# Experts four at a time on quarters of the columns, 32 slots each

## What was changed

Four experts share the 128 columns, 32 slots each, and there are 12 rounds in place of 20 blocks. The first eight rounds hold three fixed experts and one overflow group, the last four two fixed experts and two overflow groups. There are 16 overflow groups of up to 32 tokens. Fixed experts come as before on SyncE's queue, in one transfer per chunk; the overflow groups' come by indirect transfers from GpSimd, whose row numbers lie beyond the bound, and move nothing, for a group without tokens. A fixed chunk is asked for when the one six before it has been used, an overflow chunk when the one four before it has. The tables for the slots come from the host instead of being shifted on VectorE, and the modulation weights from the 22nd tile on are loaded after the overflow weights.

```diff
-HALF = 64
-PAIRS_E = N_EXP // 2
-OVER = 4
-BLOCKS = PAIRS_E + OVER
+MOD_BEFORE = 21
+LANE = 32
+LANES = P // LANE
+ROUNDS = 12
+FULL = 8
+GROUPS_O = 16
+ENOUGH = (S - 1) // LANE
 EXP_CHUNKS = 6
-NW = 10
+NW = EXP_CHUNKS
+OW = 4
+
+
+def experts_of(r):
+    return list(range(3 * r, 3 * r + 3)) if r < FULL else list(range(FULL + 2 * r, FULL + 2 * r + 2))
...
-        EXPERT_CHUNKS = EXP_CHUNKS * BLOCKS
+        EXPERT_CHUNKS = EXP_CHUNKS * ROUNDS
 
         def expert_slot(n):
 
-            s = n % NW
-            if s < RING:
-                whole = ring[:, s, :]
-            elif s < RING + BUFS:
-                whole = SCR[:, (s - RING) * SLOT:(s - RING + 1) * SLOT]
-            else:
-                half = HHF if s < RING + BUFS + 2 else HLF
-                whole = half[:, ((s - RING - BUFS) % 2) * SLOT:((s - RING - BUFS) % 2 + 1) * SLOT]
-            return whole.rearrange("p (e n) -> p e n", e=2)
+            c = n % NW
+            whole = (ring[:, :, :].rearrange("p a n -> p (a n)") if c < 2 else SCR[:, :] if c < 4 else
+                     HHF[:, :] if c == 4 else HLF[:, :])
+            at = 3 * CHUNK * (c % 2 if c < 4 else 0)
+            return whole[:, at:at + 3 * CHUNK].rearrange("p (e n) -> p e n", e=3)
+
+        def over_slot(n):
+
+            s = n % OW
+            if s < 2:
+                return BR[:, s * CHUNK:s * CHUNK + CHUNK]
+            return JUNK[:, :] if s == 2 else TMP[:, :, :].rearrange("p a n -> p (a n)")
+
+        def lane_weights(n):
+
+            W = expert_slot(n)
+            return [W[:, 0, :], W[:, 1, :], W[:, 2, :], over_slot(n)]
 
         def wait_expert_used(eng, n):
 
@@ -503,14 +523,12 @@
             else:
                 eng.wait_ge(moe_used, (EXP_CHUNKS - 1) * b + c + 1)
 
-        def halves(b):
-
-            return 2 if b < BLOCKS - 1 else 1
-
-        def expert_landed(n):
-
-            return n % NW, sum(16 if m < EXP_CHUNKS * PAIRS_E else 16 * halves(m // EXP_CHUNKS)
-                               for m in range(n % NW, n + 1, NW))
+        def wait_landed(eng, n):
+
+            eng.wait_ge(moe_landed[n % NW], 16 * (n // NW + 1))
+            eng.wait_ge(over_landed[n % OW], 16 * (n // OW + 1))
+            if n // EXP_CHUNKS >= FULL:
+                eng.wait_ge(more_landed[n % NW], 16 * (n // NW - FULL + 1))
...
             def load_expert_chunk(n):
 
-                b, c = divmod(n, EXP_CHUNKS)
-                slot, _ = expert_landed(n)
-                if n < RING:
-                    wait_used([m for m in range(plan.n_before_moe) if m % RING == n][-1])
+                r, c = divmod(n, EXP_CHUNKS)
+                if n < 2:
+                    for m in range(n, n + 2):
+                        wait_used([x for x in range(plan.n_before_moe) if x % RING == m][-1])
                 elif n < NW:
                     sp.wait_ge(tile_ready, after_router)
                 else:
                     wait_expert_used(sp, n - NW)
-                if b < PAIRS_E:
-                    sp.dma_start(expert_slot(n), t["w_exp"][2 * b:2 * b + 2, c].rearrange("e p n -> p e n")
-                                 ).then_inc(moe_landed[slot], 16)
-                    return
-                if not experts:
-                    sp.wait_ge(ids_ready, 1)
-                    for j in range(2 * OVER - 1):
-                        experts.append(sp.value_load(IDS[0:1, j:j + 1], min_val=0, max_val=N_EXP - 1))
-                for h in range(halves(b)):
-                    e = experts[2 * (b - PAIRS_E) + h]
-                    sp.dma_start(expert_slot(n)[:, h, :],
-                                 t["w_exp"][bass.ds(e, 1), c].rearrange("e p n -> p (e n)")
-                                 ).then_inc(moe_landed[slot], 16)
+                e = experts_of(r)
+                sp.dma_start(expert_slot(n)[:, 0:len(e), :], t["w_exp"][e[0]:e[-1] + 1, c].rearrange("e p n -> p e n")
+                             ).then_inc(moe_landed[n % NW], 16)
...
+            rows_of = t["w_exp"].rearrange("e c p n -> (e c p) n")
+
+            def load_overflow(n, j, dst, landed_at):
+
+                gp.indirect_dma_start(
+                    out=dst, out_offset=None, in_=rows_of,
+                    in_offset=bass.IndirectOffsetOnAxis(ap=IDS[:, j:j + 1], axis=0),
+                    element_offset=(n % EXP_CHUNKS) * P * CHUNK,
+                    bounds_check=(N_EXP - 1) * EXP_CHUNKS * P + P - 1, oob_is_err=False).then_inc(landed_at, 16)
+
+            def overflow():
+
+                gp.wait_ge(ids_ready, 1)
+                for n in range(EXPERT_CHUNKS):
+                    r = n // EXP_CHUNKS
+                    if n == OW - 1:
+                        gp.wait_ge(gathered, 4)
+                    if n >= OW:
+                        wait_expert_used(gp, n - OW)
+                    load_overflow(n, r, over_slot(n), over_landed[n % OW])
+                    if r >= FULL:
+                        wait_expert_used(gp, n - NW)
+                        load_overflow(n, r + ROUNDS - FULL, expert_slot(n)[:, 2, :], more_landed[n % NW])
+
             gp.wait_ge(tile_ready, plan.tile_at["n_mix"] + 1)
-            for n in range(MOD_TILES):
+            for n in range(MOD_BEFORE):
+                load_mod(0, n)
+            overflow()
+            for n in range(MOD_BEFORE, MOD_TILES):
...
-                    slot, count = expert_landed(n)
-                    pe.wait_ge(moe_landed[slot], count)
-                    W = expert_slot(n)
+                    wait_landed(pe, n)
+                    W = lane_weights(n)
                     for kk in range(2):
                         k = 2 * q + kk
-                        for h in range(halves(b)):
-                            at = (b % 2) * P + h * HALF
-                            mm = pe.matmul(GU[h * HALF:h * HALF + HALF, :], XS[:, (b // 2) % 2, k, at:at + HALF],
-                                           W[:, h, kk * 512:kk * 512 + 512], start=(k == 0), stop=(k == KD - 1))
+                        for h in range(LANES):
+                            at = (b % 2) * P + h * LANE
+                            mm = pe.matmul(GU[h * LANE:h * LANE + LANE, :], XS[:, (b // 2) % 2, k, at:at + LANE],
+                                           W[h][:, kk * 512:kk * 512 + 512], start=(k == 0), stop=(k == KD - 1),
+                                           tile_position=(0, h * LANE))
                     mm.then_inc(moe_used, 1)
...
-                        slot, count = expert_landed(n)
-                        pe.wait_ge(moe_landed[slot], count)
-                    W = expert_slot(n)
+                        wait_landed(pe, n)
+                    W = lane_weights(n)
                     if half and f == FT - 1:
                         mm.then_inc(moe_used, 1)
-                    for h in range(halves(b)):
-                        mm = pe.matmul(YB[half][h * HALF:h * HALF + HALF, :],
-                                       HIDT[:, b % 2, f * P + h * HALF:f * P + h * HALF + HALF],
-                                       W[:, h, half * 512:half * 512 + 512], start=(f == 0), stop=(f == FT - 1))
+                    for h in range(LANES):
+                        mm = pe.matmul(YB[half][h * LANE:h * LANE + LANE, :],
+                                       HIDT[:, b % 2, f * P + h * LANE:f * P + h * LANE + LANE],
+                                       W[h][:, half * 512:half * 512 + 512], start=(f == 0), stop=(f == FT - 1),
+                                       tile_position=(0, h * LANE))
                 mm.then_inc(y_ready, 1)
...
-            for b in range(BLOCKS):
+            for b in range(ROUNDS):
                 nxt = b // 2 + 1
                 gate_up(b)
                 if b:
                     scatter(b - 1)
                 turn_hidden(b)
-                if 2 * nxt < BLOCKS:
+                if 2 * nxt < ROUNDS:
                     gather(nxt, 2 * (b % 2))
                 down(b, 0)
-                if 2 * nxt < BLOCKS:
+                if 2 * nxt < ROUNDS:
                     gather(nxt, 2 * (b % 2) + 1)
                 down(b, 1)
-            scatter(BLOCKS - 1)
+            scatter(ROUNDS - 1)
...
-                step(dve.tensor_scalar(MORE, n, HALF + 0.5, None, ALU.is_gt))
-                step(dve.scalar_tensor_tensor(out=MORE, in0=n, scalar=2 * HALF + 0.5, in1=MORE, op0=ALU.is_gt,
-                                              op1=ALU.add))
-                step(dve.scalar_tensor_tensor(out=MORE, in0=n, scalar=3 * HALF + 0.5, in1=MORE, op0=ALU.is_gt,
-                                              op1=ALU.add))
+                step(dve.tensor_tensor(PAST, n.rearrange("p (o e) -> p o e", o=1).broadcast_to([P, ENOUGH, N_EXP]),
+                                       STEPS.rearrange("p (j o) -> p j o", o=1).broadcast_to([P, ENOUGH, N_EXP]),
+                                       ALU.is_gt))
+                step(dve.tensor_reduce(MORE, PAST.rearrange("p j e -> p e j"), AX.X, ALU.add))
...
```

(75 more changed lines are left out.)

## The computation

```python
def hierarchical_moe(h, w_rg, b_rg, w_re, b_re, w_gate, w_up, w_down):
    ...
    g_sel = jnp.argmax(g_prob, axis=-1)
    ...
    top_p, top_i = lax.top_k(jax.nn.softmax(e_in_group, axis=-1), TOP_K)
    top_p = top_p / jnp.sum(top_p, axis=-1, keepdims=True)
    expert_id = g_sel[:, None] * EXPERTS_PER_GROUP + top_i
    combine = jnp.sum(jax.nn.one_hot(expert_id, N_EXPERTS, dtype=jnp.float32)
                      * (g_w * top_p)[..., None], axis=1)
    y = jnp.zeros_like(hf)
    for grp in range(N_GROUPS):
        sl = slice(grp * EXPERTS_PER_GROUP, (grp + 1) * EXPERTS_PER_GROUP)
        hid = jax.nn.silu(jnp.einsum('td,edf->tef', hf, w_gate[sl])) * jnp.einsum('td,edf->tef', hf, w_up[sl])
        y = y + jnp.einsum('tef,efd->td', hid * combine[:, sl, None].astype(hid.dtype), w_down[sl])
    return y.reshape(b, s, d)
```

## The kernel as it stood

| | before |
|---|---|
| median of three runs | 2202.3 us (2199.4 to 2202.9) |
| the profiled execution, its own time | 2208.3 us |
| its span | 2206.5 us |
| TensorE busy, share of the span | 2058.1 us, 93% |
| VectorE busy | 1244.1 us, 56% |
| ScalarE busy | 929.1 us, 42% |
| read from HBM | 362.03 MB, mean 165 GB/s |
| first and last gate or up matmul of the experts (L1022) | 304.1 and 593.5 us |

### Its profile

One profiled execution on the slowest core, in us unless ns is written; L12 is line 12 of the kernel. 1 busy time (PEld: TensorE's weight loads), 2 busy tenths in 40 slices (PEclk: granted clock), 3 DMA queues, 4 the chain that ended last, 5 costly groups with the idle time before them and its releaser, 6 DMA issues.

```text
span 2206.5 us, 29264 instructions
## 1 busy us (share of the span) xinstructions
PE 2058.1 (93%) x11412; PEld 1585.7 (72%) x11412; DVE 1244.1 (56%) x2204; ACT 929.1 (42%) x1600; POOL 53.1 (2%) x104
## 2 busy tenths in 40 slices
PE   7989879999979959999999999999999999999999
PEld 7859744554467745546888878888877654999999
DVE  4657743333267664675343676666674366566665
ACT  4454322222265333666223353223246466445553
POOL 0000000000000000000000000000000000000000
PEclk8989889999989978999999999999999999999999
DMA  8616479999735530011333254456544100554553
GB/s 293 200 54 215 145 295 408 409 409 408 300 115 191 162 131 20 1 39 39 97 100 101 87 173 150 143 174 191 196 154 133 47 20 20 172 174 150 179 186 134
DMA packets 210394, 364.96 MB, mean 165 GB/s; under 512 B 7762, under 2 KB 152658, under 8 KB 209362
## 3 DMA queue, kind: packets, MB, share of 16 engines
q1 hardware_dynamic: 195858, 307.52, 40.0%
q0 software_dynamic: 14400, 55.58, 7.5%
HBM read 362.03 MB, written 1.05 MB: 165 GB/s over the span
## 4 chain that ended last, share of the span: by engine, by line
PE 83%; DVE 9%; ACT 4%; issue 2%; DMA 2%; DVEq 0%; SPq 0%; ACTq 0%
PE PS L737 18%; PE PS L738 18%; PE PS L739 18%; PE PS L1022 6%; PE PS L1048 3%; PE PS L843 3%; PE PS L859 2%; PE PS L1059 2%; PE PS L1004 2%; DVE JUNK L1879 2%; PE PS L871 2%; DVE CR L1589 2%; ACT CR L1229 1%; PE PS L1159 1%; PE PS L849 1%
## 5 line engine op out<-in xcount | busy, mean ns | idle before, releaser
L1589 DVE TENSOR_TENSOR CR<-ring,CR 128x1024 fp32r<-128x1024 f32 x328 | 399.5, 1222 | 380.8 <-ACT CR L1229 366.4
L737 PE MATMUL PS<-HH,CR 128*128 128x256 f32 (+1 forms) x1488 | 506.3, 340 | 49.0 <-DVE CR L1589 27.7
L738 PE MATMUL PS<-HL,CR 128*128 128x256 f32 (+1 forms) x1488 | 496.6, 334 | 0.0
L739 PE MATMUL PS<-HH,CR 128*128 128x256 f32 (+1 forms) x1488 | 495.9, 333 | 0.0
L1229 ACT ACTIVATE CR<-ring 128x1024 fp32r<-128x1024 f32 x328 | 343.6, 1050 | 287.6 <-PE PS L739 286.3
L737 PEld LDWEIGHTS PS<-HH,CR 128*128 128x128 f32 x1488 | 291.3, 196 | 85.8 <-issue 60.0
L737 PE MATMUL PS<-AR,CR 128*128 128x256 f32 (+1 forms) x960 | 318.8, 332 | 10.0 <-DVE AR L1698 10.0
L738 PE MATMUL PS<-AR,CR 128*128 128x256 f32 (+1 forms) x960 | 317.7, 331 | 0.0
L739 PE MATMUL PS<-AR,CR 128*128 128x256 f32 (+1 forms) x960 | 317.6, 331 | 0.0
L738 PEld LDWEIGHTS PS<-HL,CR 128*128 128x128 f32 x1488 | 291.4, 196 | 28.9 <-issue 4.1
L739 PEld LDWEIGHTS PS<-HH,CR 128*128 128x128 f32 x1488 | 290.9, 195 | 25.4
(11 more groups left out here) (240 smaller groups left out, 2534.6 us busy)
## 6 DMA issues: line engine op xcount, KB each, us to landing
ring<-in_w_in SPq DMA_DIRECT2D x66, 1024.0 KB, 5.3
ring<-in_ffn_w SPq DMA_DIRECT2D x64, 1024.0 KB, 5.3
ring<-in_w_exp SPq DMA_DIRECT2D x30, 1024.0 KB, 10.9
SCR<-in_w_exp SPq DMA_DIRECT2D x30, 1024.0 KB, 11.5
LC<-in_w_mod POOLq DMA_DIRECT2D x48, 512.0 KB, 3.9
BR<-in_w_mod POOLq DMA_DIRECT2D x48, 512.0 KB, 3.9
HHF<-in_w_exp SPq DMA_DIRECT2D x18, 1024.0 KB, 11.6
HLF<-in_w_exp SPq DMA_DIRECT2D x18, 1024.0 KB, 12.1
```

What stands on the lines that cost most here:

```text
L737: pe.matmul(bank, wh, xh, start=start, stop=False)
L738: pe.matmul(bank, wh, xl, start=False, stop=False)
L739: return pe.matmul(bank, wl, xh, start=False, stop=stop)
L1589: dve.tensor_tensor(lo, src, hi, ALU.subtract).then_inc(lo_done, 1)
```

## Measured

Run time went down by 1.4%.

| | before | after |
|---|---|---|
| median | 2201.7 us of 4 runs (2199.4 to 2202.9) | 2170.1 us of 4 runs (2164.5 to 2174.0) |
| ratio, 95% interval | | 0.9856 (0.9827 to 0.9885) |
| span of the profiled execution | 2206.5 us | 2172.2 us |
| TensorE busy, share of the span | 2058.1 us, 93% | 1961.5 us, 90% |
| GpSimd busy | 53.1 us | 148.6 us |

The kernel became faster by 31.6 us at the median, 1.4%, with an interval clear of 1. The stage of the experts is 37.0 us shorter; the profiled spans differ by 34.3 us. The rest, 2.7 us, lies behind the stage; that remainder is from 1597.5 to 1605.4 us long in the six traces of this study, so it is no more than they scatter. The new tables for the slots, built ahead of the stage, show nothing: the first gate matmul starts at 304.1 us before and at 303.9 after.

What follows compares the result with a forecast made beforehand. The experts' stage was taken as bound by TensorE and DMA at nearly coinciding limits, with TensorE waiting for weights after the change. 51 - 8 - 12 - 6 = 25 us off 2202 gave 2177 us, range 2150 to 2212 us.

Steps and rivals of the forecast that it cites:

- The limits: Experts' stage before: TensorE's 15.0 us a block and the transfers' 15.4 us for two experts nearly coincide.
- Four lanes in the time of two: Experts' matmuls: TensorE must run four lanes in the time of two, making 12 rounds 180 us of work.
- The transfers' term, 51 us: Expert weight loads: after those landing ahead, the rest take 223 us at 409 GB/s against 274, 51 us less.
- One overflow group, 8 us: Overflow groups: groups past 32 tokens are rare; one is taken to load 3.15 MB, giving back 8 us.
- The last four rounds, 12 us at 3 each: Rounds of two fixed experts: twelve indirect issues on GpSimd and a landing behind them give back 12 us.
- The clock, 6 us: TensorE in the experts' stage: gaps while it waits for weights can lower its clock, giving back 6 us.
- The modulation loads behind the experts without cost: Later modulation weights: their loads move behind the experts' loads at no cost.
- The way to the other side, uneven routing: Overflow groups: ten hold tokens, giving back 77 us instead of 8, ending at 2246 us; chance of slower 0.19.

## Afterwards

### Why the prediction was right, and where it was not

**The main cause.** The kernel became 31.6 us faster because two limits of the experts' stage that nearly coincided were lifted together: TensorE's work fell from 20 blocks of 15.0 us to 12 rounds of about 15 (15.3 in the shortest round measured, in the four-lane kernel without indirect transfers), and the transfers fell by the 22.0 MB of seven overflow groups without tokens. As built, neither alone does it. The kernel before with only those 22.0 MB left out took 2202.1 us, ratio 1.0005 (0.9988 to 1.0022), and the four-lane kernel made to load them took 2210.8 us in its one run, with a stage of 309.1 us. With both, the stage went from 299.9 to 262.9 us. The 309.1 us contain about 20 us for transfers that move nothing, told below; without them fewer rounds alone would be worth an estimated 11 us.

The chain of waits of the kernel after (start us, length us, what), in its last full rounds and behind them, shows what holds it there now:

```profile
443.42 1.97 PE PS L1055 x16
...
466.91 3.64 PE PS L1055 x16
470.55 2.17 PE PS L1093 x16
...
478.80 0.38 POOL JUNK L689
...
480.10 6.22 DMA SCR<-in_w_exp,IDS
...
486.66 5.83 PE PS L1055 x32
...
502.07 6.88 DMA SCR<-in_w_exp,IDS
...
509.19 6.51 PE PS L1055 x32
...
532.17 5.26 PE PS L1055 x32
...
551.32 2.47 PE PS L1055 x16
...
553.94 2.90 PE PS L1055 x16
```

Read in order: from the end of a round's down matmuls it goes over GpSimd's issues to the landing of a transfer that moves nothing, and only then to the matmuls of the next two chunks (x32). Those run below the full clock, at which sixteen take 1.97 us (the first row) and thirty-two 3.64 (measured in the kernel with one indirect transfer a chunk).

**The limits.** The prediction held that TensorE's 15.0 us and the transfers' 15.4 us a block nearly coincide. Right, and the runs sharpen it: ahead of use lay ten chunks where a block needs six, and with that head start it was TensorE that paced every block, at 15.0 us with the overflow weights and without them.

**Four lanes in the time of two.** Right: a chunk's sixteen matmuls of four lanes took 1.97 us, eight of two lanes 1.89. The Trainium skill, "TensorE: Matmul & The Clock Gate", section "Why this matters for your kernels", says that small outputs placed in different groups of 32 columns run side by side, and gives 2.38 times for three tiles; these rows agree in kind, with four against two.

**The transfers' term, 51 us.** Mis-sized: 62.7 us. That is the stage of before, 299.9 us, less that of the four-lane kernel with no indirect transfer at all, 237.2 us. The 51 us compared the ends of the transfers in both kernels, 274 us against 223. But it wasn't the transfers that ended the stage before: its 299.9 us are 20 blocks of TensorE's 15.0. TensorE ended 24 us behind the computed end of the transfers (a first chunk is used, and the next one asked for, about 2 us behind the first gate matmul, at 306 us; 306 + 274 = 580 us, against 604), as it worked off buffers filled ahead. In the kernel with no indirect transfer the same sum (2 us behind its first gate matmul at 296.4, and 223 us) gives 521.4 us, and the stage ends at 533.6, 12 us behind. That this lag is the missing 12 us is worked out, not shown by a run of its own.

**One overflow group, 8 us.** Mis-sized: none has a token, so 0. The price of a filled group was right: with one overflow group of each full round made to load its weights, a round took 30.9 us against 23.5, which is 7.4 us, where 7.7 was assumed.

**The last four rounds, 12 us at 3 each.** Leaving out every indirect transfer took 20.0 us off that part, 5 a round, in which the low clock is contained. The chunks behind the wait took 23.0 us in the four rounds (5.83, 6.51, 5.26, and 2.47 + 2.90), where four times 3.64 us at the full clock are 14.6: 8.4 us of the 20.0. The 11.6 us that are left, 2.9 a round, are the wait itself, close to the 3 allowed. That split is worked out from the chains, and no run separates the two. The prediction priced the issue on GpSimd rightly, at about twice a plain one (0.99 against 0.53 us), and named a landing behind it. That landing is the larger part: 5.2 to 7.0 us in the last rounds for a transfer that moves nothing, behind a wait for one of four buffers that comes free only as the round before ends. TensorE waits 4.39, 4.73, 4.92 and 3.70 us for it in the four rounds.

**The clock, 6 us.** Mis-sized: an estimated 10.1 us. To the 8.4 us above comes one chunk ahead of them that took 3.64 us in place of 1.97 (466.91 us, granted clock 0.50). That leaves 4.0 of the 5.7 us that the first part of the stage lost, for the landing of the first transfers and a rate of 401 instead of 409 GB/s. The mechanism is real in the kernel after, where the granted clock is 0.85 in the window from 441 us, and where matmuls of 1.07 us, at the lower of the two levels (1.2 GHz), stand behind waits of 4.39, 4.73 and 4.92 us, but in a full round also behind one of 2.04 us. It is not a matter of idle share alone: without indirect transfers TensorE had work for 38.76 of 55 us, waited at most 1.93 us ahead of a chunk's matmuls in the full rounds, and held 1.00 through the stage. Nor is it one of the last wait alone: with one indirect transfer a chunk, matmuls stood at the full clock behind a wait of 3.51 us and at the lower level behind one of 3.47.

**The modulation loads behind the experts without cost.** Nothing speaks against it: the stretch behind the stage is 1605.4 us after and 1602.5 before, within the scatter of the six traces.

**The way to the other side, uneven routing.** It did not come: no group holds a token. The kernel with seven groups made to load their weights shows that its price was sound, 7.4 us a group: it took 2210.8 us, no faster than before.

**The sum.** 62.7 - 25.7 = 37.0 us for the stage, against 51 - 26 = 25 us forecast. The gain of the transfers was 12 us too small and the group that never came 8 us too dear, against 18 us allowed for the last rounds and the clock where 25.7 were lost. The 12 us that are left of this became 7 at the median, as that moved by 31.6 us and not by 37.0. So the mechanism of the gain was right, but that 2177 us came so near is in part luck: errors of both signs cancelled.

### What to carry to other kernels

Where two limits stand within a few per cent of each other, as 15.0 us of matmuls and 15.4 us of transfers did here, price a change by the one that is left: each alone gave nothing in the kernels as built, both gave 37 us of the stage. A transfer that is skipped on the device is not free: its issue, and above all its landing, stays in the chain of waits, so ask for it a landing time (here 7 us) ahead of its use, with buffers that come free early enough; no run here tried that. Read the landing, not the issue, when such a transfer is to be costed.

### What the runs showed of the hardware

- An indirect transfer whose rows all lie beyond the bound moves packets of about 4 bytes (0.06 MB in 13824 packets for 96 of them), yet the profile's count of HBM reads rises as if it had read everything: 340.66 MB with none of them, 378.41 with 72 and 390.99 with 96, which is 0.524 MB each, a whole half chunk of 128 rows of 4 KB. With 42 of the 96 really moving 22.0 MB the count is 390.99 MB again. Whether HBM truly delivers these bytes isn't shown; they cost the stream little, 401 instead of 409 GB/s, 0.5 us a round for six transfers against 7.4 us for six that move their data.
- Where the chain of waits passes through one, it lands 5.2 to 7.3 us after its issue while the other queue streams at about 400 GB/s. The Trainium skill, "DMA: Bandwidth & Descriptors", section "Anatomy of one DMA — SWDGE (gpsimd) path", gives about 2.0 us plus the bytes at 436 GB/s for a transfer of GpSimd, which for 0.5 MiB would be an estimate of 3.2 us. The traces show 1.6 to 2.3 times that, under load, and for no bytes; the measurement decides.
- Without indirect transfers TensorE held the full clock, 1.00, for all of the stage with waits of 1.4 to 1.9 us ahead of the chunks of the full rounds (work for 70% of the window), and in the kernel after it fell to the lower level in a round where such a wait was 2.04 us; with one indirect transfer a chunk it was at the full clock behind a wait of 3.51 us. What sets the fall apart wasn't tested.
